# Expert-query projection split by tokens for the first head, with the rest of its columns moved behind the second head's scores

### What is the reference?

```python
def peer_ffn(x, w_q, sub_keys, expert_u, expert_v):      # x: 272 tokens, the last 256 are used
    q = (xb @ w_q).reshape(TOK_BLOCK, PEER_HEADS, 2, PEER_DHALF)      # 8 heads x 2 halves x 128
    s = jnp.einsum('thcd,hcnd->thcn', q, sub_keys).astype(jnp.float32)
    top_s, top_i = lax.top_k(s, K)                                    # K = 16
    cand = top_s[:, :, 0, :, None] + top_s[:, :, 1, None, :]
    best_s, best_c = lax.top_k(cand.reshape(TOK_BLOCK, PEER_HEADS, K * K), K)
    ...
    e = (i1 * PEER_NKEYS + i2).reshape(TOK_BLOCK, PEER_HEADS * K)     # 128 expert rows per token
    gate = jax.nn.softmax(best_s, axis=-1).reshape(TOK_BLOCK, PEER_HEADS * K)
    u = expert_u[e]
    act = jax.nn.gelu(jnp.einsum('td,ted->te', xb, u), approximate=False)
    coef = (gate * act.astype(jnp.float32)).astype(xb.dtype)
    return jnp.einsum('te,ted->td', coef, expert_v[e])
```

### What does the change do?

The first head's two column tiles are formed for the first 128 tokens alone (`pqa0`, `pqa1`), and its scores for these tokens follow at once. The other 128 tokens' columns of these two tiles are formed behind the second head's scores, as a second pass over the same weights. ScalarE's copies follow the same order. Nothing is left out of the computation. Since the names `pq0` and `pq1` now stand for the second pass, the release of the first `w_q` slot, which goes by `pq1`, is behind that pass.

```diff
@@ make_plan
-    for j in range(2 * PH):
+    for j in range(2):
+        turned(f"pqa{j}")
+    for m in range(2):
+        plan.add(f"xn0_{m}", XN_BANKS[0] + m)
+    turned("sc0_0")
+    for j in (2, 3, 4, 0, 1, *range(5, 2 * PH)):
         turned(f"pq{j}")
-        if j == 1:
-            for m in range(2):
-                plan.add(f"xn0_{m}", XN_BANKS[0] + m)
-            turned("sc0_0")
-        elif j == 4:
+        if j == 4:
             turned("sc0_1")
@@ ScalarE
-            for m in range(2 * PH):
+            for m in range(2):
+                pb = wait_group(act, f"pqa{m}")
+                a.activation(pq[:, m, 0:P], pb[:, 0:P], ACT.Copy).then_inc(free(f"pqa{m}"), 1)
+            scores_out(0, 1)
+            for m in (2, 3, 4, 0, 1, *range(5, 2 * PH)):
                 pb = wait_group(act, f"pq{m}")
-                a.activation(pq[:, m, :], pb[:, 0:SEQ], ACT.Copy).then_inc(free(f"pq{m}"), 1)
-                if m == 1:
-                    scores_out(0, 1)
-                elif m == 4:
+                c = slice(P if m < 2 else 0, SEQ)
+                a.activation(pq[:, m, c], pb[:, 0:c.stop - c.start], ACT.Copy).then_inc(free(f"pq{m}"), 1)
+                if m == 4:
                     scores_out(1, 1)
@@ TensorE
-                wait_out(pe, *[f"pq{j}" for j in columns])
+                wait_out(pe, *[f"pqa{j}" if j < 2 and tt == 0 else f"pq{j}" for j in columns])
...
-            def whole_query(j):
+            def whole_query(name, j, tokens):
 
                 w = slot(SLOTS["w_q"] + j // 2)
-                pb = open_bank(f"pq{j}")
+                pb = open_bank(f"{name}{j}")
                 for kt in range(KT):
-                    if j == 0:
+                    if name == "pqa" and j == 0:
                         pe.wait_ge(h_whole, KT * WHOLE_AT[6] + kt + 1)
-                    last = mm(pb[:, 0:SEQ], w[:, kt, P * (j % 2):P * (j % 2 + 1)], hT[:, kt, real],
-                              start=kt == 0, stop=kt == KT - 1)
+                    last = mm(pb[:, 0:tokens.stop - tokens.start], w[:, kt, P * (j % 2):P * (j % 2 + 1)],
+                              hT[:, kt, tokens], start=kt == 0, stop=kt == KT - 1)
                 last.then_inc(group_done, 1)
 
-            for j in range(2 * PH):
-                whole_query(j)
-                if j == 1:
-                    natural("xn", hT, 0)
-                    scores(0, 0, 1)
-                elif j == 4:
+            for j in range(2):
+                whole_query("pqa", j, slice(META, META + P))
+            natural("xn", hT, 0)
+            scores(0, 0, 1)
+            for j in (2, 3, 4, 0, 1, *range(5, 2 * PH)):
+                whole_query("pq", j, slice(META + P, META + SEQ) if j < 2 else real)
+                if j == 4:
                     scores(0, 1, 1)
```

### Where does the old version spend its time?

The page is one execution under the profiler, slowest core; times in us unless marked ns, Lnnn a source line. Parts: engine busy times, 40 slices in busy tenths (PEclk is TensorE's granted clock), DMA queues, the critical chain, the costliest instruction groups (busy, mean ns, idle before and its releaser), DMA issues.

```text
span 1617.1 us, 25144 instructions
## 1 busy us (share of the span) xinstructions
PE 1403.6 (87%) x9312; PEld 1049.5 (65%) x9312; DVE 1087.0 (67%) x2137; ACT 560.9 (35%) x1029; POOL 532.9 (33%) x620
## 2 busy tenths in 40 slices
PE   7999999999899999989988994877777768777775
PEld 7888999999899999878878982322222223222221
DVE  5556775568877555797757599966676767675445
ACT  5545664447566344423233113221212122212110
POOL 8200000010000000000000067777777777777770
PEclk9999999999999999999998997999999989999999
DMA  7443655554465454331225399999999999999995
GB/s 240 129 145 105 182 182 181 183 158 142 141 183 192 147 182 146 105 105 56 80 79 182 105 373 400 409 409 410 409 410 409 409 409 409 411 408 409 410 409 237
DMA packets 206243, 407.92 MB, mean 252 GB/s; under 512 B 10626, under 2 KB 136876, under 8 KB 206140
## 3 DMA queue, kind: packets, MB, share of 16 engines
q0 software_dynamic: 74096, 269.52, 42.0%
q1 hardware_dynamic: 131884, 136.54, 26.5%
q10 hardware_dynamic: 160, 0.53, 0.1%
HBM read 405.49 MB, written 1.05 MB: 251 GB/s over the span
## 4 chain that ended last, share of the span: by engine, by line
PE 50%; DMA 22%; DVE 12%; issue 8%; POOL 6%; ACT 2%; POOLq 0%; DVEq 0%; SPq 0%; ACTq 0%
PE banks L2134 12%; PE banks L2136 12%; PE banks L2135 12%; DMA arena<-in_expert_u_dram,eidx 6%; DMA xT<-in_expert_u_dram,eidx 5%; PE banks L2324 3%; DMA h_raw<-in_expert_u_dram,eidx 3%; DVE arena L1989 2%; POOL wring L874 2%; DMA wring<-in_expert_v_dram,eidx 2%; POOL arena L874 2%; PE banks L2565 2%; DMA sq<-in_expert_v_dram,eidx 2%; DMA arena<-in_expert_v_dram,eidx 2%; DMA sq<-in_expert_u_dram,eidx 2%
## 5 line engine op out<-in xcount | busy, mean ns | idle before, releaser
L1364 DVE TENSOR_TENSOR w_a_low<-wring,w_a_high 128x1024 fp32r<-128x1024 f32 x192 | 234.8, 1225 | 124.4 <-ACT w_a_high L915 122.1
L874 POOL DMA_INDIRECT arena<-in_expert_u_dram,eidx x99 | 93.2, 942 | 614.3 <-DVEq L1969 581.1
L915 ACT ACTIVATE w_a_high<-wring 128x1024 fp32r<-128x1024 f32 x192 | 202.0, 1053 | 159.3 <-PE banks L2136 157.2
L2134 PE MATMUL banks<-h_high,w_a_high 128*128 128x256 f32 (+1 forms) x832 | 236.8, 285 | 1.7 <-ACT arena L1052 1.2
L2136 PE MATMUL banks<-h_high,w_a_low 128*128 128x256 f32 (+1 forms) x832 | 234.3, 282 | 0.0
L2135 PE MATMUL banks<-h_low,w_a_high 128*128 128x256 f32 (+1 forms) x832 | 234.2, 282 | 0.0
L1307 ACT ACTIVATE arena<-ident,arena 128x128 f32<-128x128 f32 x238 | 89.6, 398 | 386.3 <-PE banks L2600 346.6
L2600 PE MATMUL banks<-arena 128*128 128x512 f32 x340 | 168.2, 626 | 55.7 <-DMA arena<-in_expert_v_dram,eidx 40.8
L2600 PE MATMUL banks<-wring,arena 128*128 128x512 f32 x308 | 149.4, 614 | 43.8 <-DMA wring<-in_expert_v_dram,eidx 37.6
L1989 DVE CUSTOM_DVE_ANT_0 arena<-arena,banks 128x1024 f32<-128x1024 f32 x99 | 120.9, 1221 | 72.3 <-DMA arena<-in_expert_u_dram,eidx 69.2
L2600 PEld LDWEIGHTS banks<-arena 128*128 128x128 f32 x340 | 60.9, 195 | 162.5 <-ACT arena L1307 84.7
(11 more groups left out here) (413 smaller groups left out, 2738.2 us busy)
## 6 DMA issues: line engine op xcount, KB each, us to landing
wring<-in_mlp_w_dram SPq DMA_DIRECT2D x64, 1024.0 KB, 5.4
wring<-in_w_in_dram SPq DMA_DIRECT2D x19, 1024.0 KB, 5.2
wring<-in_sb_w_qkv_dram SPq DMA_DIRECT2D x12, 1024.0 KB, 5.8
wring<-in_rg_w_in_dram SPq DMA_DIRECT2D x8, 1024.0 KB, 5.3
wring<-in_w_q_dram SPq DMA_DIRECT2D x8, 1024.0 KB, 5.3
wring<-in_sb_w_o_dram SPq DMA_DIRECT2D x4, 1024.0 KB, 5.2
wring<-in_rg_w_o_dram SPq DMA_DIRECT2D x4, 1024.0 KB, 5.2
wring<-in_w_o_dram SPq DMA_DIRECT2D x4, 1024.0 KB, 7.6
```

The lines of the kernel that those rows point to most:

```text
L874: g.indirect_dma_start(out=grow(j), out_offset=None, in_=(expert_u, expert_v)[which][0], in_offset=bass.IndirectOffsetOnAxis(ap=eidx[:, tt ...
L915: a.activation(unit(n, 0), raw_unit(n), ACT.Copy).then_inc(w_high, 1)
L1364: v.tensor_tensor(unit(n, 1), raw_unit(n), unit(n, 0).bitcast(F32), ALU.subtract).then_inc(w_split, 1)
L2134: mm(dst, left[0], right[0], start=first, stop=False)
```

### How long did it take before?

| what | value |
|---|---|
| time, median of 3 (lowest to highest) | 1618.1 us (1616.95 to 1618.68) |
| the profiled execution's own time | 1618.83 us |
| its span | 1617.1 us |
| mean granted TensorE clock over the span | 0.974 |
| busy share of the span: PE, DVE, ACT, POOL | 87%, 67%, 35%, 33% |
| queue of the gathers (q0): MB, share of 16 DMA engines over the span | 269.52 MB, 42.0% |
| queue of the weights (q1): MB, share | 136.54 MB, 26.5% |

### Did it help?

The kernel needs nearly the same time, 0.19% more.

| | kernel before | changed kernel |
|---|---|---|
| median of 40 runs | 1618.37 us | 1621.77 us |
| lowest to highest | 1616.44 to 1622.53 | 1619.00 to 1625.63 |
| ratio, 95% interval | | 1.0019 [1.0014, 1.0024] |
| span of the profiled execution | 1617.1 us | 1617.5 us |
| start of the first query matmul (T) | 909.59 us | 907.95 us |

The change costs 0.19%, which is 3.1 us [2.3, 3.9] by the ratio. The two profiled spans differ by only 0.4 us. The changed kernel's profiled execution reached the stage 1.64 us sooner; nothing ahead of T was changed, and over the eight profiles of this study T lies anywhere between 907.0 and 912.7 us. The profiled execution of the changed kernel, at 1619.21 us, is 2.6 us faster than its median; that of the kernel before, at 1618.83 us, is 0.5 us slower than its own.

The account below looks back on a forecast made before the run. The prediction took full DMA engines, from about 941 to 1600 us, as the bound. A deficit of 1.9 to 2.3 us of transfer work by 941 us, carried to the end, gave 1620.0 us, range 1616.6 to 1622.8 us.

Parts of the forecast that it names:

- bound by DMA work from 941 us on: From about 941 to 1600 us the sixteen DMA engines are full (share 1.03, 409 GB/s); transfer work done by 941 us counts.
- the first gather and the second head's scores 3.45 us sooner: At the first two query tiles, halving the columns saves 3.45 of 6.91 us; first gather moves from 929.28 to about 925.8 us.
- under 0.2 us: TensorE's total loss from splitting the two tiles into two passes, as the second weight load hides.
- the ninth gather (number 8): The gather going at 939.96 us waits for TensorE's pq7, which does not move; only the eight ahead gain.
- the release at about 929.2 us: Weight slot 4 is released behind the second pass, no longer at 916.7 us; slot 5 queues behind it.
- the DMA work that is missing: Work done from 917 to 941 us: 16.3 us before, 14.0 to 14.4 us after, so 1.9 to 2.3 us short.
- the deficit: The 1.9 to 2.3 us of missing DMA work, carried to the end because nothing later is idle enough.
- the backlog of gathers: Ahead of pq8, TensorE may stand a few us waiting for slot 4; waiting gathers should cover that.
- The strongest way to the other side: Two loads slip into holes between early gathers, the whole 3.45 us is kept: 1614.7 us; chance of faster 0.12.
- the moved weight loads: Loads of slots 4 and 5, 6.2 us of DMA work from 917 to 929 us, now fall among the gathers.

### Why was the prediction right, and which of its terms were off?

The main cause. The change costs 3.1 us [2.3, 3.9] because the weight slot that the first two query tiles use is handed back only behind the second pass, 19.6 us into the stage and not 7.1 us. The stage is the part from the first query matmul on (909.59 us in the profile before). Two weight loads of 1 MB then leave a stretch in which the DMA engines have nothing else to do and join the one in which they are full at 409 GB/s nearly to the end. With that late release put into the kernel before, and nothing else, it took 1621.46 us, 3.1 us [1.6, 4.5] more. With the release made early in the changed kernel, by a copy of the first slot, it took 1616.68 us, 0.8 us less than before [2.3 less, 0.6 more].

The steps one by one:

- The prediction took the stage to be bound by DMA work from 941 us on. Right: in both kernels the DMA engines' share is 1.03 at 409 GB/s from 120 to 600 us into the stage, and the 0.73 MB that the changed kernel is behind at 120 us is still 0.73 MB at 600 us. One more load of 1 MB that nobody reads cost 1.8 us [0.3, 3.2].
- It had the first gather and the second head's scores 3.45 us sooner, from half of the 6.91 us that the first two tiles took. Both came 3.17 us sooner: 32 records of 128 columns took 3.74 us, 0.117 us each and not 0.108 us. The second pass took 13.95 us, the chain's piece with three whole tiles behind it, less 48 x 0.216 us for these, or 3.6 us, so the two passes cost 0.4 us more than the whole tiles, where under 0.2 us was said. A small miss.
- It said that the ninth gather (number 8), held until query tile pq7 is done, does not move, so that only the eight ahead of it gain. Right: it went 30.78 us into the stage, 30.37 us before, with 4.46 us of waiting ahead of it.
- It put the release at about 929.2 us, which is 19.6 us into the stage, as measured. It put the DMA work that is missing when the engines are full at 1.9 to 2.3 us, by taking them as full again from 927.0 us, 17.4 us into the stage. They were not: from 7 to 19.5 us into the stage the share was 0.08, where full from 17.4 us on would make it 2.1 / 12.5 = 0.17. At 55.5 us, with the same weights moved in both kernels, the changed kernel was 1.06 MB or 2.6 us behind.
- It said that the deficit is carried to the end, since nothing later is idle enough to give it back. That step missed: 0.33 MB or 0.8 us had come back by 120 us, nearly all of it from 55.5 to 79.5 us, where the kernel before moved 394 GB/s and the changed one 408 to 410 GB/s. What is left, 0.73 MB / 409 GB/s = 1.8 us, is near the forecast's 1.9 us because the two misses nearly cancel, which is luck. The profiles differ by 2.04 us from the stage's start to the end.
- It expected TensorE to stand for a few us ahead of query tile pq8 and the backlog of gathers to cover that. TensorE stood 4.26 us, and the DMA share of the changed kernel is 1.01 or more in every window from 19.5 us into the stage, but for another reason than said. With TensorE alone delayed by 6.5 us and the loads early, the backlog did not last: 349 GB/s for 12 us, and 1.5 us [0, 2.9] lost. In the changed kernel the late loads were moved in that stretch.
- The strongest way to the other side was that the whole 3.45 us are kept. Even with the weight slot handed back early they are not: both heads' scores early gave 0.8 us. The traces show two places where the advance is lost. With both heads early, VectorE's dot products began 3.15 us sooner, but it then waited 1.22 and 1.78 us for the two rows that are still held until pq7; the gather that waits for VectorE to give its place back went 57.05 us into the stage, 1.20 us sooner than the 58.25 us of before. With the second pass put directly behind the first head's scores, the second head's indices came no sooner, that gather went at 57.65 us, and the DMA engines, 2.5 us ahead until 55.5 us, dropped to 320 GB/s. Taking the hold at pq7 away in this last order changed nothing (1617.53 us against 1617.77 us); with both heads early it was not tried. What an engine gains by starting early is lost where its next work is made by another.

The sum: 1620.0 us was forecast, 1.9 us over the median of 1618.1 us known then. The ratio makes it 3.1 us; the measured 1621.77 us lies in the stated range, 1616.6 to 1622.8 us. The direction and the main mechanism, the moved weight loads, were right, and the size was about 1.2 us short. The one pair of profiles shows 2.04 us. What makes the rest is open: the profiled execution of the changed kernel is 2.6 us faster than the median of its 40 runs, so the pair can be off by as much, and the runs set what the early start gives back in the presence of the late loads only between nothing (by the times, both kernels with the late release have the ratio 1.0019) and 1.6 us (711.17 us against 709.55 us from the stage's start, by the profiles).

The Trainium skill ("DMA: Bandwidth & Descriptors", "Issuing engines are not separate DMA queues") says that DMAs issued from different engines run on the same 16 DMA engines and interleave. This case agrees: SyncE's load of the weight slot for pq8 and pq9, issued among GpSimd's gathers, held TensorE until 14.6 us after its issue, where loads of that size took 5.2 us on the idle engines.

### What carries over to other kernels?

When work is reordered, follow the releases as well as the results: a second use of a buffer moved to later moves its refill too, and a refill that leaves an idle stretch of a shared resource for a full one costs time whoever waits for it. It can cost less than its transfer where the resource has something to spare later: two loads of 3.1 us each, moved with nothing else changed, cost 3.1 us [1.6, 4.5]. Count what is moved by fixed points of the stage, from the stage's own start, and compare kernels by that, at more than one point (the gap here was 2.6 us at 55.5 us and 1.8 us from 120 us on); the spans of two profiles hid 1.6 us of the 2.0 us here. And before an early start is booked as gain, look for the next thing that its consumer or supplier must make: if that does not come sooner, the resource runs short later.

### What did the runs show of the hardware?

A megabyte of weights costs the DMA engines more time than a megabyte of gathered rows. The kernel before, 905 to 1000 us (queue, packets, MB, share of 16 engines over these 95 us):

```profile
q0 software_dynamic: 6641, 24.21, 65.3%
q1 hardware_dynamic: 4361, 4.38, 14.2%
```

The gathers (q0, about 3.6 KB a packet) take 0.653 x 95 / 24.21 = 2.56 us per MB, the weights (q1, about 1 KB a packet) 0.142 x 95 / 4.38 = 3.08 us. The Trainium skill ("Perfetto Trace Analysis", "DMA Optimizations") says that small DMAs, under 2 KB, have significant overhead per transfer. It speaks of whole DMAs; each load here is one DMA of 1 MB in packets of about 1 KB, and per packet these rows point the same way.

The time that a load takes to land among gathers is far longer than its share of the work. For the four last loads of the query weights (median us from issue to landing, first the kernel before, then the changed kernel):

```profile
wring<-in_w_q_dram SPq DMA_DIRECT2D x4, 1024.0 KB, 9.6
```

```profile
wring<-in_w_q_dram SPq DMA_DIRECT2D x4, 1024.0 KB, 21.8
```

In the changed kernel TensorE's granted clock was 0.86 over the 12 us in which it stood 4.26 us for the slot, having been busy without a gap until then. It was 0.50, which is 1.2 GHz, from 942 to 944 us, right behind the stand, and 1.00 again from 946 us. The 16 records of query tile pq8 took 5.14 us behind the stand, and 3.62 us in the run where 15 more matmuls kept TensorE busy ahead of them. The stand cost TensorE 1.5 us more than its own length. The Trainium skill ("TensorE: Matmul & The Clock Gate", "HAM oscillation — how this bites in real kernels") tells of the same, a wait for DMA that throttles TensorE so that the next work starts cold.
